# A two-layer retention and pooling trunk on eight cores: one distance tile in the front, gated conditioning loads, dummy matmuls, pooling as a band matrix

## The diff under test

The front loads one tile of distances and derives the other seven and the context distances on VectorE. It squares the first token block earlier, and orders the loads anew: the first block among the first conditioning halves, each of the first two key panels ahead of its half of the second block. The second block's squares and their sums come in later key units. GpSimd's first conditioning loads wait for the first key panel, the later ones for a late gate panel. Small matmuls of constants into spare banks stand at several places where TensorE waits. The pooling layer multiplies the scaled tokens with the maps first (tokens on partitions), and then with a band matrix that holds window mean minus identity and the reciprocal root, one row per token; the shift enters as one more token column, and the band's parts are made by GpSimd during the feed-forward. The last three panels of the last product are taken by output half. Of the diff, the parts that matter:

```diff
...
-BACK_SQUARED = (4, KD)
+BACK_SQUARED = (0, 6, KD)
...
+def keep_busy(nc, c, bank, count):
+    for _ in range(count):
+        nc.tensor.matmul(c.ps[:, bank, 0:P], c.ones_d[:, :], c.ones_d[:, :], start=True, stop=True)
...
+                sp.dma_start(dist[:, 0, :], a["dist"][:, 0, :]).then_inc(c.small_in, 16)
                 load_half(2)
-                sp.dma_start(dist[:, :, :], a["dist"]).then_inc(c.small_in, 16)
-                sp.dma_start(dist_ctx[:, :, :, :], a["dist_ctx"]).then_inc(c.small_in, 16)
                 load_half(3)
...
-                for n in range(4, 2 * FIRST):
-                    load_half(n)
-                for n in range(4):
+                def load_front(n):
                     ks = slice(2 * n, 2 * n + 2)
                     sp.dma_start(h[:, ks, whole(0)], a["xT"][:, ks, whole(0)]).then_inc(c.x_in[n], 16)
+                load_half(4)
+                load_half(5)
+                load_front(0)
+                load_half(6)
+                load_front(1)
+                load_half(7)
+                load_front(2)
+                load_front(3)
                 panels.load_to(sp, Q0 + QT)
                 for n in range(2):
                     ks = slice(n * KD // 2, (n + 1) * KD // 2)
+                    panels.load_to(sp, K0 + n + 1)
                     sp.dma_start(h[:, ks, whole(1)], a["xT"][:, ks, whole(1)]).then_inc(c.x_in[n], 16)
-                    panels.load_to(sp, K0 + n + 1)
...
                 copy_row(1)
                 decay_weights(1)
                 decay_weights(2)
+                square_front(0)
+                square_front(1)
                 copy_row(2)
...
+                square_front(3)
                 warm(nc, c, ACT.Sqrt)
                 act.wait_ge(own_mean, 1)
                 nc.scalar.activation(c.rstd_own[:, :], ps[:, OWN_MEAN, 0:WIN], ACT.Sqrt, bias=c.eps[:, 0:1]).then_inc(rooted, 1)
                 shift_own(range(HALF))
+                square_front(4)
+                square_front(5)
                 copy_row(3)
-                square_front(0)
-                square_front(1)
+                square_front(6)
+                square_front(7)
                 shift_own(range(HALF, KD))
...
-                dve.wait_ge(logs, 3)
+                for s in range(CT):
+                    nc.vector.tensor_scalar(dist_ctx[:, 0, s, :], dist[:, 0, :], float(CTX - s * P), 0.0, ALU.add, ALU.max).then_inc(logs, 1)
+                    nc.vector.tensor_scalar(dist_ctx[:, 1, s, :], dist[:, 0, :], -float(SEQ + s * P), 0.0, ALU.add, ALU.min).then_inc(logs, 1)
+                for s in range(1, LT):
+                    nc.vector.tensor_scalar(dist[:, s, :], dist[:, 0, :], -float(s * P), None, ALU.add).then_inc(logs, 1)
+                dve.wait_ge(logs, 3 + LT - 1 + 2 * CT)
...
-                for k in range(1, KD):
...
+                add_front(range(6, KD))
...
                 for v in range(2, W_RING):
                     split_w(v)
                 for u in range(UNITS):
+                    if u < len(BACK_SQUARED):
+                        if u:
+                            split_w(2 * u + 2)
+                            split_w(2 * u + 3)
+                        for k in range(max(1, BACK_SQUARED[u - 1]) if u else 1, BACK_SQUARED[u]):
+                            add_square(k)
                     if u >= 2:
                         rotate(u - 2)
-                    if 0 < u < UNITS - 1:
+                    if len(BACK_SQUARED) <= u < UNITS - 1:
...
-                pool.wait_ge(ada_mm, 2 * FIRST)
+                pool.wait_ge(panels.done, K0 + 1)
                 c.ada.load_to(pool, EARLY * KD)
...
+                pe.wait_ge(ready, 2)
+                keep_busy(nc, c, COLUMNS, 16)
...
+                keep_busy(nc, c, COLUMNS, 5)
                 turn_row(FIRST - 1)
+                keep_busy(nc, c, COLUMNS, 10)
...
             def _(pool):
+                pool.wait_ge(c.panels.done, G0 + VT - 4)
                 c.late.load_to(pool, LATE * KD)
...
-                    next_norm.act_square(nc, act, x_sq, x, k, added)
-                next_norm.act_root(nc, act, c.eps)
+                    act.wait_ge(added, k + 1)
+                    nc.scalar.activation(x_sq[:, k, 0:n], x[:, k, :], ACT.Square).then_inc(pool_norm.squared, 1)
+                    if k == KD // 2 + 1:
+                        act.wait_ge(z_mm, KD)
+                        nc.scalar.activation(z[:, 0:D // 2], ps[:, Z_BANKS[0], :], ACT.Copy).then_inc(z_copied, 1)
+                act.wait_ge(pool_norm.mean, 1)
+                nc.scalar.activation(rms[:, 0:1], ps[:, MEAN_BANKS[0], 0:1], ACT.Sqrt, bias=c.eps[:, 0:1]).then_inc(pool_norm.rooted, 1)
+                act.wait_ge(pool_norm.mean, 2)
+                nc.scalar.activation(rms[0:ROWS, 1:2], ps[0:ROWS, MEAN_BANKS[1], 0:1], ACT.Sqrt, bias=c.eps[0:ROWS, 0:1]
+                                     ).then_inc(pool_norm.rooted, 1)
+                act.wait_ge(z_mm, 2 * KD - 1)
+                nc.scalar.activation(z[:, D // 2:], ps[:, Z_BANKS[1], :], ACT.Copy).then_inc(z_copied, 1)
+                act.wait_ge(z_mm, 2 * KD)
+                nc.scalar.activation(z_rest[0:ROWS, D // 2:], ps[0:ROWS, REST_BANKS[1], :], ACT.Copy).then_inc(rest_copied, 1)
+                for i, m in enumerate(tiles):
+                    act.wait_ge(pooled, i + 1)
+                    nc.scalar.activation(own_sq[:, i, :], x[:, m, own], ACT.Square).then_inc(next_norm.squared, 1)
+                act.wait_ge(next_norm.mean, 1)
+                nc.scalar.activation(next_norm.rstd[:, :], next_norm.bank[:, 0:OWN], ACT.Sqrt, bias=c.eps[:, 0:1]
+                                     ).then_inc(next_norm.rooted, 1)
...
+                def window_sums(rows, of, side, to):
+                    for g, width in enumerate(WINDOWS):
+                        lo, hi = width // 2, WIN - width // 2 + 1
+                        off = width // 4
+                        src, at0, at1 = (of, -1, 0) if g == 0 else (level[:, side, (g - 1) % 2], -off, off)
+                        pool.wait_ge(summed, 2 * len(WINDOWS) * side + 2 * g)
+                        nc.gpsimd.tensor_tensor(level[rows, side, g % 2, lo:hi], src[rows, lo + at0:hi + at0], src[rows, lo + at1:hi + at1],
+                                                ALU.add).then_inc(summed, 1)
+                        pool.wait_ge(summed, 2 * len(WINDOWS) * side + 2 * g + 1)
+                        nc.gpsimd.tensor_tensor(to[rows, g, :], level[rows, side, g % 2, own], c.share[rows, g, :], ALU.mult).then_inc(summed, 1)
...
+                pool.wait_ge(summed, 4 * len(WINDOWS))
+                for rows, of, to in ((every, unit, band), (few, unit_rest, band_rest)):
+                    count = rows.stop
+                    nc.gpsimd.tensor_tensor(to[rows, :, :], to[rows, :, :],
+                                            of[rows, own].unsqueeze(1).broadcast_to([count, len(WINDOWS), OWN]), ALU.subtract
+                                            ).then_inc(prepared, 1)
...
+                    if m >= 2:
+                        dve.wait_ge(pool_norm.squared, m)
+                        if m >= 3:
+                            dve.wait_ge(sq_added, m - 2)
+                        nc.vector.tensor_tensor(x_sq[:, 0, 0:n], x_sq[:, 0, 0:n], x_sq[:, m - 1, 0:n], ALU.add).then_inc(sq_added, 1)
                     dve.wait_ge(panels.done, out0 + (m + 1) * len(OUT_PARTS))
                     nc.vector.scalar_tensor_tensor(x[:, m, :], ps[:, HID_BANKS + m % OUT_BANKS, 0:n], c.part(0, 5)(m),
                                                    x[:, m, :], ALU.mult, ALU.add).then_inc(added, 1)
+                    dve.wait_ge(added, m + 1)
+                    nc.vector.tensor_scalar(xg[:, m, 0:n], x[:, m, :], c.gain[:, 2, m:m + 1], None, ALU.mult).then_inc(scaled, 1)
+                    if m == KD // 2 + 1:
+                        dve.wait_ge(z_mm, KD)
+                        nc.vector.tensor_copy(z_rest[0:ROWS, 0:D // 2], ps[0:ROWS, REST_BANKS[0], :]).then_inc(rest_copied, 1)
+                dve.wait_ge(prepared, COLUMNS + UNITS + 2)
+                dve.wait_ge(pool_norm.rooted, 1)
+                nc.vector.reciprocal(rstd[:, 0:1], rms[:, 0:1]).then_inc(pool_norm.inverted, 1)
+                dve.wait_ge(pool_norm.inverted, 1)
+                nc.vector.tensor_scalar(band[:, :, :], band[:, :, :], rstd[:, 0:1], None, ALU.mult).then_inc(band_scaled, 1)
+                dve.wait_ge(pool_norm.rooted, 2)
+                nc.vector.reciprocal(rstd[0:ROWS, 1:2], rms[0:ROWS, 1:2]).then_inc(pool_norm.inverted, 1)
+                dve.wait_ge(pool_norm.inverted, 2)
+                nc.vector.tensor_scalar(band_rest[0:ROWS, :, :], band_rest[0:ROWS, :, :], rstd[0:ROWS, 1:2], None, ALU.mult
+                                        ).then_inc(rest_scaled, 1)
+                for i, m in enumerate(tiles):
+                    dve.wait_ge(mapped, i + 1)
```

(155 more changed lines are left out.)

112 lines of the change are left out of this document (26 added, 86 removed).

## The program it belongs to

```python
D_MODEL = 1024; SEQ = 1024; DEPTH = 2; CTX_LEN = 256; RET_HEADS = 4; FFN_HIDDEN = 2816
POOL_WINDOWS = (2, 4, 8, 16)

def _rmsnorm(x, w): return x * rsqrt(mean(x * x, -1) + EPS) * w
def _modulate(h, shift, scale): return h * (1.0 + scale) + shift
def _swiglu(h, w_in, w_out):
    a, b = split(h @ w_in, 2)
    return (silu(a) * b) @ w_out

def _retention_mixer(h_lat, h_ctx, w_in, log_decay, gn_w, w_out, row, col, ctx_out):
    # decayed scores in both directions over 1024 tokens, seeded by 256 context tokens:
    # weight exp(-|log_decay| * distance), rotary q and k, group norm, silu(g) gate
    ...

def _pool_mixer(h, pool_w, pool_scale):
    # group i: mean over [t - w/2, t + w/2), valid positions only
    for gi, w in enumerate(POOL_WINDOWS):
        ...
        mean = (csg[:, hi] - csg[:, lo]) / (hi - lo)[None, :, None]
        outs.append(einsum('bld,de->ble', mean - hf[:, :, sl], pool_w[gi]))
    return concatenate(outs, -1) * pool_scale

for i in range(DEPTH):            # layer 0: retention, layer 1: pooling
    sh1, sc1, g1, sh2, sc2, g2 = split(silu(c) @ ada_w[i] + ada_b[i], 6)
    h = _modulate(_rmsnorm(x_lat, norm1_w[i]), sh1, sc1)
    y = _retention_mixer(...) if i == 0 else _pool_mixer(h, pool_w[0], pool_scale[0])
    x_lat = x_lat + g1 * y
    x_lat = x_lat + g2 * _swiglu(_modulate(_rmsnorm(x_lat, norm2_w[i]), sh2, sc2), ffn_w_in[i], ffn_w_out[i])
return _rmsnorm(x_lat, final_norm_w)
```

## The kernel as it stood

| | before |
|---|---|
| time, median of 3 runs (lowest to highest) | 697.01 us (695.06 to 697.57) |
| profiled execution: time, span of the slowest core | 698.4 us, 696.6 us |
| spans of the eight cores | 683.4 to 696.6 us |
| PE (TensorE matmul) busy | 633.4 us, 91% |
| DVE (VectorE), ACT (ScalarE), POOL (GpSimd) busy | 374.7, 231.0, 82.0 us |
| moved by DMA | 173.03 MB, mean 248 GB/s |
| PE waits for raw<-in_w_hidden (longest) | 7.0 us (4.1) |
| PE waits for w_key_lo | 4.4 us, once |
| mean granted clock of the core | 0.959 |

### Its profile

One profiled execution on the slowest core, in us unless ns is written; L12 is line 12 of the kernel. 1 busy time (PEld: TensorE's weight loads), 2 busy tenths in 40 slices (PEclk: granted clock), 3 DMA queues, 4 the chain that ended last, 5 costly groups with the idle time before them and its releaser, 6 DMA issues. The chain is left out here.

```text
span 696.6 us, 10397 instructions; the slowest of 8 cores (683.4 to 696.6 us)
## 1 busy us (share of the span) xinstructions
PE 633.4 (91%) x4268; PEld 591.7 (85%) x4268; DVE 374.7 (54%) x539; ACT 231.0 (33%) x399; POOL 82.0 (12%) x111
## 2 busy tenths in 40 slices
PE   5989799999999898999999998979999965999995
PEld 2458798999999887999999997979989964888884
DVE  0854687968787673677615512000000028799995
ACT  1563742542121150221122103000131002988873
POOL 0010001102222032233000002000051012000000
PEclk9989899999999999999999999989999986999998
DMA  8999846748899989989448888978998894699950
GB/s 262 321 304 315 254 128 178 214 112 248 263 286 267 291 274 324 298 240 269 142 128 259 241 247 256 262 251 245 308 297 261 293 303 171 207 291 337 337 222 30
DMA packets 46127, 173.03 MB, mean 248 GB/s; under 512 B 5760, under 2 KB 7424, under 8 KB 40704
## 3 DMA queue, kind: packets, MB, share of 16 engines
q1 hardware_dynamic: 31840, 125.63, 57.3%
q0 software_dynamic: 11520, 41.95, 20.5%
q10 hardware_dynamic: 2720, 4.79, 2.6%
HBM read 167.03 MB, written 0.52 MB: 241 GB/s over the span
## 5 line engine op out<-in xcount | busy, mean ns | idle before, releaser
L1354 PE MATMUL ps<-ffn_h,raw 128*128 128x144 f32 x704 | 91.4, 294 | 9.8 <-DMA raw<-in_w_hidden 7.0
L1354 PEld LDWEIGHTS ps<-ffn_h,raw 128*128 128x128 f32 x704 | 90.6, 197 | 10.7 <-DMA raw<-in_w_hidden 7.7
L173 DVE TENSOR_TENSOR own_w_lo<-own_raw,own_w_hi 128x1024 fp32r<-128x1024 f32 x61 | 73.3, 1220 | 10.0 <-ACT own_w_hi L168 8.1
L168 ACT ACTIVATE own_w_hi<-own_raw 128x1024 fp32r<-128x1024 f32 x66 | 69.6, 1058 | 8.9 <-PE ps L1645 4.2
L923 PE MATMUL ps<-h_hi,w_key_hi 128*128 128x320 f32 x256 | 60.4, 317 | 6.5 <-DVE w_key_lo L652 4.4
L923 PE MATMUL ps<-h_lo,w_key_hi 128*128 128x320 f32 x256 | 59.3, 314 | 0.0
L923 PE MATMUL ps<-h_hi,w_key_lo 128*128 128x320 f32 x256 | 59.1, 313 | 0.0
L1331 DVE TENSOR_TENSOR ffn_u<-ps,ffn_sa 128x144 f32<-128x144 f32 x22 | 6.8, 308 | 90.7 <-PE ps L1354 90.7
L208 POOL DMA_DIRECT2D ada_ring<-in_ada_rest x40 | 29.2, 731 | 206.0 <-DVE ada_sums L223 98.3
L223 DVE SCALAR_TENSOR_TENSOR late_sums<-late_ring,cs,late_sums 128x1024 f32<-128x1024 f32 x35 | 44.9, 1283 | 9.1 <-DMA late_ring<-in_ada_rest 6.4
L923 PEld LDWEIGHTS ps<-h_hi,w_key_hi 128*128 128x128 f32 x256 | 43.5, 192 | 7.2 <-DVE w_key_lo L652 4.6
(11 more groups left out here) (200 smaller groups left out, 1104.2 us busy)
## 6 DMA issues: line engine op xcount, KB each, us to landing
raw<-in_w_mix SPq DMA_DIRECT2D x72, 512.0 KB, 6.2
own_raw<-in_w_own SPq DMA_DIRECT2D x33, 1024.0 KB, 10.2
raw<-in_w_hidden SPq DMA_DIRECT2D x44, 512.0 KB, 5.8
ada_ring<-in_ada_rest POOLq DMA_DIRECT2D x40, 512.0 KB, 7.1
late_ring<-in_ada_rest POOLq DMA_DIRECT2D x40, 512.0 KB, 7.9
raw<-in_w_ffn_out SPq DMA_DIRECT2D x16, 512.0 KB, 5.4
first_halves<-in_ada_first SPq DMA_DIRECT2D x4, 1024.0 KB, 12.9
scratch<-keys ACTq DMA_DIRECT2D x32, 128.0 KB, 5.5
```

Source lines behind the costliest of these rows:

```text
L168: self.nc.scalar.activation(self.hi[:, p % SPLIT, :], self.raw(p), ACT.Copy).then_inc(self.high, 1)
L173: ops.tensor_tensor(self.lo[:, p % SPLIT, :], self.raw(p), self.hi[:, p % SPLIT, :], ALU.subtract).then_inc(done, 1)
L1354: mm = nc.tensor.matmul(ps[:, t % HID_BANKS, 0:n], panels.tile(first + t, k), h[:, k, :], start=k == 0, stop=k == KD - 1)
```

## Forecast, written ahead of the run

TensorE, busy 633.4 of 696.6 us, was taken to bind, except for transfers at the front and waits at pooling. 9 + 1 + 11 + 1 + 1.4 + 1 - 1 = 23.4 us off 697.0 gave 673.6, set at 675; range 667 to 684.

## On the chip

New time over old: 0.9885, so faster.

| | before | after |
|---|---|---|
| time, median (lowest to highest) | 697.29 us (695.06 to 697.57, and once 736.22) | 689.31 us (687.23 to 691.33) |
| ratio, 95% interval | | 0.9885 (0.9847 to 0.9924) |
| profiled execution: time, span of the slowest core | 698.4, 696.6 us | 691.33, 689.5 us |
| PE, DVE, ACT, POOL busy | 633.4, 374.7, 231.0, 82.0 us | 656.9, 371.4, 232.1, 83.4 us |
| mean of the eight cores' spans | 690.1 us | 679.3 us |

The kernel is 8 us faster, where 22 were forecast. That is 1.2% (interval 0.8 to 1.5%): clearly not zero, but under the 2% from which a change counts as faster here. The stages tell where the rest went.

The account below looks back on a forecast made before the run.

Parts of the forecast that it names:

- Front, forecast 9 us and 1 more from the clock: At the front, where transfers bind: 4.2 MB dropped, deferred or put behind the first key panel, 13 us of transfer, counted as 9.
- The 1 us from the clock: First key products: dummy products lift the granted clock of 0.77 and 0.92 at the front, 1 us more.
- Pooling, forecast 11 us: Last residual to first product of the last feed-forward: 23.5 us, mostly VectorE window sums, gets 11 us shorter.
- the forecast's 12.5 us: Pooling layer: new chain of square, mean, root, scaled band, sixteen products with residual adds, second norm; about 12.5 us by like operations.
- The gate before the later conditioning loads: Hidden panels: the gate may give back 1 us of the 7.0 that these panels cost.
- this way to a slower kernel: Key and mixing stages: gated conditioning sums come late and hold TensorE by more than both gains, about 703 us; slower 0.02.
- Clock at the last feed-forward, forecast 1 us: Behind the pooling layer: 1 us more from the clock, on top of the 11 us.
- The last output by halves, forecast 1.4 us: At the end: residual work of the first half, 1.4 us from 688.5, goes under the last products.
- The 1 us charged for dummies: Whole kernel: the added dummies cost about 1 us, taken off the sum of gains.

## Looking back

### Why the prediction was wrong

The forecast was 675 us, from 697; the kernel took 689.3, outside the range of 667 to 684. It is faster because of the front: on the mean of the cores, the first key product comes at 65.1 us instead of 74.1, and with the new front put alone into the old kernel the time was 0.990 of before, against 0.9885 for the whole change. It misses the forecast mainly because the pooling layer that was to give 11 us gives none: small products over 128 and over 17 rows by turns ran at about half the pace of equal ones, and work moved among the output products made those 5.0 us longer. Besides, a gate makes the mixing 7.5 us longer, and that takes back most of what the last gate panels (4.8 us) and the hidden layer (4.4 us) gain. Below, clock loss is the time that a granted clock of 0.50 costs. Term by term:

**Front, forecast 9 us and 1 more from the clock: right in mechanism and in size.** Loads that were taken away or put behind the first key panel bring it earlier; its split waits 0.48 us in place of 7.26. The whole gain is 9.0 us. (The 0.81 MB taken away are seven of eight distance tiles and four context tiles, not eight of nine distance tiles; the traffic of the profiled core fell by 0.79 MB.) The 1 us from the clock came as well, as the first 48 key products took 7.8 us in place of 9.2, but not by the dummies as forecast: the new front without any dummies, on another chip, took the same 7.8, and without dummies the first key product came at 63.9 us, with them at 65.1 or 64.6. The key units still end up 1.5 us longer: the later squares hold the mean of the second block, TensorE waits 1.3 to 2.7 us for it, and the granted clock of 0.50 around that wait loses 1.7 to 3.4 us.

**Pooling, forecast 11 us: this is the step that failed most.** The forecast took sixteen products with the band "by like operations" and left out what the new form adds among the output products. Two things stood in its place. First, products over 128 rows and over 17 rows alternate, and neighbours start 0.42 us apart at the full clock, 0.72 after it halves. With the 17 rows filled up with zeros to 128, and nothing else changed but the two fills, they start 0.22 us apart, the clock never falls, and the stretch from the last output product to the last feed-forward takes 14.4 us on every core instead of 19.2 on average: the products over 17 rows cost 4.8 us, of which clock loss is 3.8. With products of equal rows the forecast's 12.5 us would have been 1.9 short. The weight loads show where the time goes: with equal rows the next weights start to load 0.11 us ahead of their product, beside the one before; with 128 and 17 by turns none starts ahead. Asking the waits once instead of in each round left the pace at 0.42 us. No run has a row of 17-row products alone, so whether the alternation or the 17 rows as such do it stays open. The Trainium skill's page "TensorEngine Tiling (Array Packing)", in its section "Key Properties", says that changing the tiling mode drains the engine. The pace of 0.42 us against 0.22 would fit such a drain, but whether a product over 17 rows changes the mode, no run here shows. Second, the products of scaled tokens with the maps and of the 17 rest columns, 0.53 us each, came onto TensorE, which has no idle time there: the output products grew from 45.3 to 50.3 us. So the two stages together took 68.8 us before and 69.5 after. With the old pooling put back into the changed kernel they took 70.3 us, as much as with the band on that chip.

**The gate before the later conditioning loads, forecast to give 1 us of the waits for hidden panels.** TensorE's waits for these panels fell from 3.1 us to 1.4 on the mean of the cores; how much of that is the gate's, no run shows. What it surely does is to free the last gate panels (53.4 to 48.6 us). But the loads now go out 8.0 us ahead of the first mixing product instead of 24.9, VectorE stands waiting for them between its sums, and the split that the mixing needs is behind those sums. TensorE waits 1.8 to 6.0 us for it, and runs at a granted clock of 0.50 after. The mixing is 85.2 us instead of 77.7; with the gate's line out it is 77.7 to 78.4 again, and with the line alone in the old kernel 83.6 and 87.6 on the two cores that had no granted clock of 0.81 there. The prediction named this way to a slower kernel, but as a rare one, and in the sum gave it nothing. What the gate costs in the end is open: the stages say 2.7 us net, the kernel without it took 0.979 of before against 0.989 with it and the old pooling on the same chip, but in the old kernel it changed nothing, and old pooling without the gate was no faster than the band with it on another chip.

**Clock at the last feed-forward, forecast 1 us, and at the hidden layer, forecast nothing: undersized.** The last feed-forward starts at the full clock and takes 2.2 us less, the hidden layer 4.4 less, 2.6 of which is clock loss that vanished and 1.7 the panel waits above. What a wait does to the clock shows in the mixing: behind a wait of 5.47 us the granted clock is 0.50 and products start 0.24 us apart, before it 0.13. By "TensorE: Matmul & The Clock Gate" of the Trainium skill, section "HAM oscillation", a wait between bursts of products throttles the clock again and the next burst starts slow; the trace agrees, with these numbers.

**The last output by halves, forecast 1.4 us:** it gave 1.0, from the last product to the end (8.1 to 7.1 us). The 1 us charged for dummies was about right: the stage from the mixing to the hidden layer, which ends with dummies, is 0.9 us longer.

A smaller part of the miss is the measure. The mean of the cores fell by 10.8 us in the profiled executions, the slowest only by 7.1: on the core that ended last the key units took 151.9 us, with more half clock and more waits for keys than elsewhere.

### What to carry to other kernels

Price work that is moved onto the bound engine, not only the chain that it shortens, and measure the pace of small products in the very order in which they will stand: here 128 and 17 rows by turns nearly doubled it, and zeros to the full 128 rows gave 4.8 us back. Before a load is held back to free bandwidth, follow who reads it: if the reader's engine also serves the bound engine further down its queue, the delay goes through. Dummies in a wait are worth time only where the products behind it bind: here that seems so in the two feed-forwards, and in the front it was not.

### What the runs showed that was not expected

- A float32 product of 128 columns starts 0.22 us after its neighbour when both are over 128 rows, and 0.42 us when one is over 128 and the other over 17, at the full clock; 0.72 at a granted clock of 0.50. With equal rows the next weights start to load 0.11 us ahead of their product, with unequal rows at its start.
- The profile shows the engine busy without a gap in that row of products (2.00 of each 2 us, with the ends modelled), and yet the granted clock fell from 1.00 to 0.50 within it, at 575 us on core 7. With equal rows, the same products in about half the time, it stayed at 1.00.
- One wait costs more than its length: that of 1.8 to 6.0 us in the mixing costs 1.7 to 5.1 us more by the granted clock of 0.50 behind it.
